# First RMSNorm's weight row spread by TensorE, two input tiles moved to the weight queue, first two groups cut by tiles

**Profile.** One profiled execution on the slowest core, in us unless ns is written; L12 is line 12 of the kernel. 1 busy time (PEld: TensorE's weight loads), 2 busy tenths in 40 slices (PEclk: granted clock), 3 DMA queues, 4 the chain that ended last, 5 costly groups with the idle time before them and its releaser, 6 DMA issues.

```text
span 1193.6 us, 19748 instructions; the slowest of 8 cores (1189.2 to 1193.6 us)
## 1 busy us (share of the span) xinstructions
PE 1172.7 (98%) x6836; PEld 627.0 (53%) x6836; DVE 601.9 (50%) x944; ACT 271.4 (23%) x631; POOL 166.2 (14%) x283
## 2 busy tenths in 40 slices
PE   7899999999999999999999999999999999999997
PEld 7544454454454454476776754445445445445455
DVE  3753343443453345777876746344344334334476
ACT  4611111111101112345544421111111111111233
POOL 4400000000000001335543510000000000000012
PEclk9999999999999999999999999999999999999999
DMA  9879006006004008381320527601501402400123
GB/s 207 236 124 180 7 1 106 1 1 106 1 13 68 1 5 128 63 124 36 51 50 19 115 39 111 102 1 17 91 1 26 81 1 36 72 1 1 46 114 142
DMA packets 71281, 75.31 MB, mean 63 GB/s; under 512 B 45584, under 2 KB 45584, under 8 KB 71184
## 3 DMA queue, kind: packets, MB, share of 16 engines
q0 software_dynamic: 21024, 41.95, 22.4%
q1 hardware_dynamic: 50016, 31.84, 10.3%
q10 hardware_dynamic: 144, 0.26, 0.1%
HBM read 94.15 MB, written 10.03 MB: 87 GB/s over the span
## 4 chain that ended last, share of the span: by engine, by line
PE 93%; DMA 2%; DVE 2%; issue 1%; POOL 1%; ACT 1%; SPq 0%; POOLq 0%; DVEq 0%; ACTq 0%
PE ps L529 54%; PE ps L560 27%; PE ps L634 6%; PE ps L812 4%; PE ps L657 2%; DMA xres<-xp 1%; DMA ring<-w_in 1%; DVE hp L416 0%; POOL wsum L694 0%; POOL scr L699 0%; ACT junk L403 0%; PE ps L440 0%; DVE xres L819 0%; DVE tbuf L772 0%; PE ps L857 0%
## 5 line engine op out<-in xcount | busy, mean ns | idle before, releaser
L529 PE MATMUL ps<-hT,ring 128*128 128x512 bf16 (+2 forms) x3680 | 683.9, 340 | 1.3 <-ACT junk L403 1.2
L529 PEld LDWEIGHTS ps<-hT,ring 128*128 128x128 bf16 x3680 | 334.5, 98 | 332.4 <-issue 5.1
L540 DVE TENSOR_TENSOR scr<-scr,ps 128x512 bf16<-128x512 f32 (+2 forms) x230 | 134.8, 587 | 454.9 <-PE ps L529 449.2
L560 PE MATMUL ps<-ring,scr 128*128 128x512 bf16 x1488 | 354.3, 379 | 1.1 <-DVE xres L567 1.1
L567 DVE SCALAR_TENSOR_TENSOR xres<-ps,xres 128x512 f32<-128x512 f32 x406 | 275.1, 689 | 52.5 <-PE ps L560 45.9
L538 ACT ACTIVATE scr<-ps 128x512 f32<-128x512 f32 (+2 forms) x230 | 118.5, 516 | 757.3 <-PE ps L529 755.4
L560 PEld LDWEIGHTS ps<-ring,scr 128*128 128x128 bf16 x1488 | 143.6, 98 | 164.2 <-issue 2.1
L634 PE MATMUL ps<-hT,ring 128*128 128x256 bf16 (+1 forms) x864 | 94.5, 268 | 0.0
L403 ACT ACTIVATE junk<-xres 128x1024 bf16<-128x1024 f32 x67 | 70.6, 1054 | 77.1 <-DVE xres L567 40.5
L634 PEld LDWEIGHTS ps<-hT,ring 128*128 128x128 bf16 x864 | 81.3, 98 | 12.1 <-issue 0.3
L352 POOL DMA_DIRECT2D ring<-ffn_gate x14 | 10.2, 726 | 506.7 <-PE ps L529 386.9
(11 more groups left out here) (69 smaller groups left out, 307.8 us busy)
## 6 DMA issues: line engine op xcount, KB each, us to landing
ring<-ffn_gate POOLq DMA_DIRECT2D x9, 1024.0 KB, 11.4
ring<-ffn_up POOLq DMA_DIRECT2D x9, 1024.0 KB, 16.2
ring<-ffn_down POOLq DMA_DIRECT2D x9, 1024.0 KB, 10.6
yp<-xres SPq DMA_DIRECT2D x16, 512.0 KB, 2.6
xres<-xp SPq DMA_DIRECT2D x14, 512.0 KB, 10.8
ring<-w_in POOLq DMA_DIRECT2D x4, 1024.0 KB, 12.6
ring<-w_out POOLq DMA_DIRECT2D x2, 1024.0 KB, 18.4
gbc<-norm_ffn SPq DMA_DIRECT2D x2, 512.0 KB, 10.9
```

The costliest lines, as they stand in the source:

```text
L529: ins = e.matmul(ps[bank][:, 0:N], lhsT=ring_gu(slot[0])[:, slot[1] + jj, kc, :], rhs=hT[:, kc, tok0:tok0 + N], start=(kc == 0), stop=(kc ...
L540: P.op("dve", lambda e: e.tensor_tensor(out=aT[:, buf, jj, off:off + N], in0=sg[:, sk, 0:N], in1=ps[ub][:, 0:N], op=ALU.mult), reads=[("sg ...
L560: ins = e.matmul(ps[db][:, 0:512], lhsT=aT[:, buf, jj, ti * 128:(ti + 1) * 128], rhs=ring_dn(ds)[:, do + jj, dh * 512:(dh + 1) * 512], sta ...
```

**Timings so far.**

| | before |
|---|---|
| time, median of 3 runs | 1193.72 us |
| time of the profiled execution | 1195.26 us |
| its span on the slowest core (core 3) | 1193.6 us |
| spans of the 8 cores | 1189.2 to 1193.6 us |
| TensorE busy | 1172.7 us (98%) |
| VectorE, ScalarE, GpSimd busy | 601.9, 271.4, 166.2 us |
| busy share of the DMA engines in the first three 29.8 us slices | 9, 8, 7 tenths |

**Task.**

```python
def rmsnorm(x, g):
    inv = lax.rsqrt(jnp.mean(x * x, axis=-1, keepdims=True) + EPS)
    return (x * inv) * g                       # g: one weight per channel (1024)

def swiglu(h, w_gate, w_up, w_down):
    return (jax.nn.silu(h @ w_gate) * (h @ w_up)) @ w_down

x = x + 0.5 * swiglu(rmsnorm(x, norm_ffn1), ffn1_gate, ffn1_up, ffn1_down)   # 1024 -> 2816 -> 1024
x = x + mixer(rmsnorm(x, norm_mix))            # projection, short convolution, pooling, projection
x = x + 0.5 * swiglu(rmsnorm(x, norm_ffn2), ffn2_gate, ffn2_up, ffn2_down)
y = rmsnorm(x, norm_final)
```

**Change tried.** The repeated load of the first weight row becomes a load of 4 KB into one partition, on ScalarE's queue. Two matmuls with a row of ones spread it over the partitions into two PSUM banks, and VectorE copies the two halves into `gbc`. Tile 3 moves from SyncE's queue to GpSimd's, behind the first gate and up pieces, and tile 4 stays on it; tile 5 moves from GpSimd's queue to SyncE's, behind the third up piece. Four more groups of eight warm-up matmuls are listed. The gate and up products of group 0 are cut into 256, 128 and 128 tokens, and those of group 1 into 128, 128 and 256 tokens; the bookkeeping of the product buffer `aT` goes by tiles, no longer by halves.

```diff
-NFILL = 18
+NFILL = 22
...
+    ones = SCR[0:1, 3424:3552]
+    grow = wsum[0:1, :, :].rearrange("p a b -> p (a b)")
...
     load_x(0)
-    load_gbc(0, norm_ffn1)
+    P.op("act", lambda e: e.dma_start(out=grow[:, :], in_=norm_ffn1.rearrange("(o d) -> o d", o=1)),
+         writes=[("grow",)], dma=True, c=420, nbytes=4096)
+    P.op("pool", lambda e: e.memset(ones[:, :], 1.0), writes=[("ones",)], c=90)
     load_x(1)
     load_x(2)
-    load_x(3)
+    for h in range(2):
+        P.op("pe", lambda e, h=h: e.matmul(ps[6 + h][:, 0:512], lhsT=ones[:, :], rhs=grow[:, h * 512:(h + 1) * 512],
+                                           start=True, stop=True),
+             reads=[("ones",), ("grow",)], writes=[("ps", 6 + h)], c=1800)
+        P.op("dve", lambda e, h=h: e.tensor_copy(out=gbc[:, 0, h * 512:(h + 1) * 512], in_=ps[6 + h][:, 0:512]),
+             reads=[("ps", 6 + h)], writes=[("gbc", 0)], c=690)
     load_first("g", 0, after=(xload[0],))
     load_first("u", 0)
+    load_x(3, eng="pool")
     for tt in range(4):
         norm(tt, 0, pe=True)
     load_first("g", 1)
     load_first("u", 1)
     load_x(4, eng="pool")
-    load_x(5, eng="pool")
     load_first("g", 2)
     load_first("u", 2)
     for jj in range(3):
         load_first("d", jj)
-    load_x(6, after=(first_ops[("u", 2)],))
-    for tt in range(7, NT):
+    load_x(5, after=(first_ops[("u", 2)],))
+    for tt in range(6, NT):
         load_x(tt)
...
-                aids = [("aT", buf, jj, h) for h in range(2) if h * 256 < off + N and h * 256 + 256 > off]
+                aids = [("aT", buf, jj, q) for q in range(off // 128, (off + N) // 128)]
...
             if f == 1 and b == 0 and i < 2:
-                halves = [ffn_GU_ops(f, b, (g[0] + h * 256, 256, g[2][2 * h:2 * h + 2]), idx % 2, h * 256) for h in range(2)]
-                gu = [u for pair in zip(*halves) for u in pair]
+                cuts = ((0, 2), (2, 3), (3, 4)) if i == 0 else ((0, 1), (1, 2), (2, 4))
+                parts = [ffn_GU_ops(f, b, (g[0] + lo * 128, (hi - lo) * 128, g[2][lo:hi]), idx % 2, lo * 128)
+                         for lo, hi in cuts]
+                gu = [u for pair in zip(*parts) for u in pair]
```

More of the change, by code:

```diff
@@ L288, in build_nc @@
     wsum = nc.alloc_sbuf_tensor("wsum", [128, 4, 256], F32)
-    idf = nc.alloc_sbuf_tensor("idf", [128, 128], F32)
     idb = nc.alloc_sbuf_tensor("idb", [128, 128], BF16)
     stt = nc.alloc_sbuf_tensor("stt", [128, 32], F32)
+    ones = SCR[0:1, 3424:3552]
+    grow = wsum[0:1, :, :].rearrange("p a b -> p (a b)")
     nhalf = nc.alloc_sbuf_tensor("nhalf", [128, 1], F32)
+    idf = SCR[:, 3552:3680]
     deps_t = nc.alloc_sbuf_tensor("deps_t", [128, 1], F32)
@@ L314, in build_nc @@
     tbuf2 = nc.alloc_sbuf_tensor("tbuf2", [128, 256], F32)
-    FFN_SCR_IDS = [("aT", b, j, h) for b in range(2) for j in range(4) for h in range(2)] + [("sg", 0), ("sg", 1)]
+    FFN_SCR_IDS = [("aT", b, j, q) for b in range(2) for j in range(4) for q in range(4)] + [("sg", 0), ("sg", 1)]
     MIX_SCR_IDS = [("mixT", b, c) for b in range(2) for c in range(8)] + [("Csb",), ("Bsb",), ("tbuf",), ("Sa",), ("Sb",)]
@@ L563, in pe_fn @@
                         return ins
-                    d_last[0] = P.op("pe", pe_fn, reads=[("ring", ds, do + jj) for jj in range(nb)] + [("aT", buf, jj, ti // 2) for jj in range(nb)],
+                    d_last[0] = P.op("pe", pe_fn, reads=[("ring", ds, do + jj) for jj in range(nb)] + [("aT", buf, jj, ti) for jj in range(nb)],
                          writes=[("ps", db)], c=nb * 216)
@@ L889, in finish_last @@
                              reads=[("xl", 1), ("xl", 2)], dma=True, c=420, nbytes=128 * 2048))
-    P.alias([("poolb", gi) for gi in range(4)], [("iot",)])
+    P.alias([("poolb", gi) for gi in range(4)], [("iot",), ("ones",)])
+    P.alias([("F", gi) for gi in range(4)], [("grow",)])
     pre1 = {}
```

**Outcome.** Change in run time: +0.15%.

| | before | after |
|---|---|---|
| time, median of 20 runs each | 1193.76 us | 1195.48 us |
| ratio after to before, 95% interval | | 1.0015, 1.0009 to 1.0022 |
| span of the slowest core in the profiled execution | 1193.6 us | 1194.1 us |
| mean over the cores: first gate product starts | 16.4 us | 16.5 us |
| mean over the cores: first product of group 4 starts | 84.1 us | 86.2 us |

A forecast was written before the change was run, and what follows sets the result against it. TensorE was taken to bound the kernel from 17.07 us, transfers the head before it. Earlier start 2.2 plus clock 0.8 minus cuts 0.8 gave 2.2 us, 1191.5 us; the range ran from a start 4 us earlier with tighter gaps to none.

The forecast's parts named there:

- Tile 1 lands 2.2 us sooner: Kernel head: with the 512 KB load out of SyncE's queue, tile 1 comes at about 8.6 us; 2.2 us gained.
- So the first product starts at 14.9 us: Kernel head: the first gate product moves from 17.07 us to near 14.9, a gain of 2.2 us.
- The half clock goes, 0.8 us saved: First 16 products: 1.8 us are lost to the half clock; shorter wait and more warm-up save 0.8 us.
- The cuts cost 0.8 us, by narrow products at 60 ns: Groups 0 and 1: two 128-token products take 120 ns against 113 for one of 256; 0.8 us lost in both.
- Tile 5 behind the third up piece comes late: Part of the strongest way to slower: TensorE idles and falls to half clock, some 3 us lost, 1196.7 us.
- Tile 3 behind the first pieces, four more groups of warm-up: Same slower case: tile 3 late, or added warm-up ahead of ready work; some 3 us lost in all, 1196.7 us.

**Why the prediction was wrong.**

It forecast 1191.5 us, 2.2 us faster, with a range from a start 4 us earlier to no gain; the kernel took 1195.48 us, 1.7 us slower.

**Main cause.** The spread of the weight row gains what the whole was to gain: alone on the kernel before it took 1191.01 us against 1193.45, 2.4 us less. Two other parts of the change lose it. The first is the new place of tile 5, "behind the third up piece". In this kernel that is a wait for the piece to have landed, not for its issue: SyncE stood still for 23.0 us, tile 5's transfer began at 25.5 us and the tile was squared at 32.0 us on core 4; in the mean over the cores at 31.2 us, before at 24.2. Alone on the kernel before, this move cost 4.1 us (1197.57 us). The second is the cutting of the first two groups in three parts instead of two halves of 256 tokens. The table crosses the two with the other parts of the change in place; "early" is tile 5's old place on GpSimd's queue right behind tile 4. The figures are ratios to the kernel before:

| | three parts | halves |
|---|---|---|
| tile 5 late | 1.0015 (1.0009 to 1.0022) | 1.0016 (1.0007 to 1.0026) |
| tile 5 early | 1.0009 (0.9999 to 1.0020) | 0.9988 (0.9978 to 0.9997) |

Only with both put back is the kernel faster than before. With halves the late tile costs 0.28%, 3.3 us; with tile 5 early the three parts cost 0.21%, 2.5 us; either is enough to use up the gain. The two do not add up, and the traces show where: a half needs tiles 4 and 5 together, so the three parts shorten the stop on a late tile 5. (The figures are the time between the starts of TensorE's products beyond their pace, in the mean over the cores.) From 32 to 38 us TensorE lost 2.8 us with three parts and 3.5 with halves where tile 5 was late, and 0.8 and 0.9 us where it was early. The three parts' own stops lie elsewhere: 1.4 and 1.8 us from 38 to 50 us (tile 5 late and early), against 0.8 and 0.6 with halves, and, with tile 5 early, 1.2 us from 24 to 32 us, against 0.4 with halves.

**Where the time went, in one sum.** From the first gate product to the first product of group 4 every version does the same real work, some 60.5 us. (An estimate: the listed products at the pace of the traces, 109 ns for 256 columns, 56 for 128, 216 for 512. The stretches are means over the cores.) The rest is waiting, half clock and warm-up:

| version | waits and half clock, us | warm-up after the first product, us | group 4 starts, us |
|---|---|---|---|
| before | 7.1 | 0 | 84.1 |
| the change | 5.3 | 4.0 | 86.2 |
| the change without warm-up between products | 9.6 | 0 | 86.0 |
| spread row alone | 2.6 | 2.7 | 81.7 |
| the change with tile 5 early | 3.9 | 4.0 | 84.9 |
| the change with tile 5 early and halves | 2.0 | 4.0 | 82.8 |

**Point by point.**

- *Tile 1 lands 2.2 us sooner.* Right: in the mean over the cores it was squared at 7.8 us, before at 10.1.
- *So the first product starts at 14.9 us.* Wrong: 16.5 us in the mean, before 16.4. On core 4 tile 1's copy stood behind tile 2's scaling in VectorE's order until 15.72 us, and 32 warm-up matmuls, tile 2's transposes and 8 more warm-up matmuls stood ahead of the product on TensorE. A static order was fitted to estimated costs, and an earlier transfer does not by itself move what is listed behind other things. With the spread row alone the start moved by 0.2 us only (16.1); its 2.4 us came later, as fewer stops and the full clock. That they are close to the 2.2 us forecast for the start is luck.
- *The half clock goes, 0.8 us saved.* Right: the granted clock of 17 to 21 us is 1.00 on all eight cores, and was 0.57 to 0.70 on five of them. Five cores of eight that lose 1.8 us each make 1.1 us in the mean, an estimate from the 16 products at 223 ns instead of 113. It was paid with warm-up between the products, 4.0 us of it; with tile 5 late this is no loss, as the change without that warm-up shows, which took 1194.81 us and stood still instead. Whether it costs where tile 5 is early and the halves are back was not tried.
- *The cuts cost 0.8 us, by narrow products at 60 ns.* The term that was mis-sized, and of the wrong kind. The narrow products go at 56 ns, two in 112 where one of 256 takes 109, some 0.2 us in both groups. The cost is in waits: with tile 5 early, 3.9 us of them against 2.0 with halves, and 2.5 us of the kernel's time.
- *Tile 5 behind the third up piece comes late.* This stood in the prediction as the strongest way to slower, with some 3 us, and was left out of the sum, at nothing and without a reason. That is the step that failed, and with halves it cost 3.3 us. The rows of before would have shown it: an up piece took 11.8 us in the median from issue to landing, and the third was issued at 14.22 us, so a tile bound to its landing starts at about 26 us, 13 us after its old issue (DMA issues from 0 to 45 us and timeline of core 3 before):

```profile
ring<-ffn_up POOLq DMA_DIRECT2D x3, 256.0 KB, 11.8
```

```profile
14.22 0.55 POOL L352 DMA_DIRECT2D ring<-ffn_up  x1
```

- *Tile 3 behind the first pieces, four more groups of warm-up.* No loss that can be told: with both kept and the two others put back the kernel took 1191.49 us against 1192.99, ratio 0.9988, and the spread row alone has 0.9984.

The Trainium skill's page "DMA: Bandwidth & Descriptors", in "Anatomy of one DMA — SWDGE (gpsimd) path", says that a wait on a semaphore happens on the issuing sequencer before a transfer is dispatched. The trace agrees: the 23.0 us stood on SyncE's queue.

**What stays open.** Why three parts wait more than two, with tile 5 early, and which of the two groups' cuts does it. The traces show what the wait looks like: when the transposes of tile 8 begin, at 42.2 us in both, TensorE has done 15.8 us of products with three parts and 17.6 with halves (means over the cores, at the pace above). So fewer products were listed ahead of those transposes, and TensorE stood longer for scaled tiles: 2.4 us before transposes on the way to group 4, with halves 1.1. An idea, that parts taking turns on two pairs of PSUM banks hold each other up, was tried by issuing all columns of the first two parts ahead of the third. The stops for scaled tiles then fell to 1.2 us, but on seven cores a new stop came ahead of a down product, 1.5 us in the mean, for which the profile names no releaser. The kernel took 1194.45 us against 1194.32 in the old order, so the idea is neither shown nor refuted.

**What to carry to other kernels.**

Before a load is made to wait for another transfer, read that transfer's time from issue to landing and add the load's own: a tile whose load went out at 12.5 us went out at 25.5, and it was squared 7 us later in the mean over the cores. When a part of a change wins where it stands alone and the whole loses, cross the parts two by two: each of two parts here hid the other, and putting back one alone looked like little cause or none (1.0009 and 1.0016, where the change has 1.0015). Count an earlier input as gained time only where the listed order of the engines that use it lets them start.

**What the hardware showed that was not expected.**

Spreading 4 KB by two f32 matmuls with one row of weights took TensorE 3.7 us, from 3.97 to 7.68 us on core 4, and the trace has four records for the two. This fell into idle time.

```profile
3.97 3.78 PE L468 MATMUL ps<-wsum,scr 1*128 1x512 f32 x4
7.68 3.59 PE L344 MATMUL ps<-idb 128*128 128x128 bf16 x32
11.06 1.06 PE L442 MATMUL ps<-idb,hp 128*128 128x128 bf16 x8
11.91 1.88 PE L344 MATMUL ps<-idb 128*128 128x128 bf16 x16
```

The Trainium skill's page "FP8 and Floating Point Precision", "TensorE Precision Notes", says that true FP32 takes four passes through the array; the trace shows that the two took far longer than bf16 products of 512 columns, 1.9 us each at the half clock against 216 ns at the full one, and not how many passes they made.

The row of the granted clock reads 1.00 from the start, yet 32 warm-up matmuls of 128 columns took 3.4 us from 7.68 us on, 106 ns each, and the 16 from 11.91 us on went at 107, against 56 later; so on core 4 that row doesn't tell the half clock that lasted to 13.6 us.

```profile
7.70:11.00 3.30, 3.30 (x33) 3.30 (x33) 1.98 (x2) 1.47 (x3) 1.74 (x5) 1.00 1.00 228
```

The Trainium skill's page "TensorE: Matmul & The Clock Gate", "Wait — 56ns, not 53.3ns?", gives 106.7 and 55.6 ns for 128 columns at 1.2 and 2.4 GHz, and the trace agrees with both figures.
